# Eight of twelve modulation blocks summed by VectorE instead of TensorE, and gated products kept in PSUM

**Trace summary.** One profiled execution on the slowest core, in us unless ns is written; L12 is line 12 of the kernel. 1 busy time (PEld: TensorE's weight loads), 2 busy tenths in 40 slices (PEclk: granted clock), 3 DMA queues, 4 the chain that ended last, 5 costly groups with the idle time before them and its releaser, 6 DMA issues.

```text
span 1627.7 us, 20128 instructions
## 1 busy us (share of the span) xinstructions
PE 1590.7 (98%) x8043; PEld 1264.7 (78%) x8043; DVE 853.2 (52%) x1206; ACT 607.9 (37%) x972; POOL 648.0 (40%) x289
## 2 busy tenths in 40 slices
PE   7999999999999999999999998999999999999997
PEld 6876766788886877778887786787888888888886
DVE  4547586675133543333445756376687873443424
ACT  6624435564333533222322343454233332222222
POOL 3432223355731433434443345233244344444441
PEclk9999999999999999999999999999999999999999
DMA  6432211243530377763333334221143233333331
GB/s 215 117 91 65 63 55 53 85 123 108 182 112 26 99 252 261 259 204 93 104 97 109 89 89 131 65 65 53 52 157 102 78 104 91 103 92 103 92 102 53
DMA packets 272176, 178.83 MB, mean 110 GB/s; under 512 B 8385, under 2 KB 250275, under 8 KB 271828
## 3 DMA queue, kind: packets, MB, share of 16 engines
q1 hardware_dynamic: 267692, 168.14, 34.3%
q10 hardware_dynamic: 3832, 7.29, 1.2%
q0 software_dynamic: 560, 2.12, 0.4%
HBM read 171.73 MB, written 5.79 MB: 109 GB/s over the span
## 4 chain that ended last, share of the span: by engine, by line
PE 91%; DVE 4%; ACT 2%; issue 1%; DMA 1%; SPq 0%; ACTq 0%; DVEq 0%
PE ps L1159 56%; PE ps L1171 12%; PE ps L1185 5%; PE ps L1303 3%; PE ps L1308 2%; PE ps L1317 1%; PE ps L1530 1%; PE ps L1474 1%; PE ps L1249 1%; DVE cL L2314 1%; PE ps L1455 1%; PE ps L1367 1%; PE ps L1341 1%; PE ps L1353 1%; PE ps L1390 1%
## 5 line engine op out<-in xcount | busy, mean ns | idle before, releaser
L604 POOL TENSOR_TENSOR WL<-raw,WH 128x1024 fp32r<-128x1024 f32 (+2 forms) x272 | 631.7, 2325 | 942.5 <-ACT WH L640 942.1
L640 ACT ACTIVATE WH<-raw 128x1024 fp32r<-128x1024 f32 (+2 forms) x272 | 276.0, 1015 | 767.7 <-PE ps L1159 579.9
L1159 PE MATMUL ps<-hH,WH 128*128 128x512 f32 x704 | 178.8, 396 | 7.4 <-DVE cL L2314 4.6
L1159 PE MATMUL ps<-hL,WH 128*128 128x512 f32 x704 | 174.9, 391 | 0.0
L1159 PE MATMUL ps<-hH,WL 128*128 128x512 f32 x704 | 173.8, 389 | 0.0
L1159 PEld LDWEIGHTS ps<-hH,WH 128*128 128x128 f32 x704 | 132.1, 190 | 40.8 <-issue 9.0
L1159 PEld LDWEIGHTS ps<-hL,WH 128*128 128x128 f32 x704 | 132.9, 189 | 28.2
L1159 PEld LDWEIGHTS ps<-hH,WL 128*128 128x128 f32 x704 | 132.1, 188 | 27.5
L1171 PE MATMUL ps<-hH,WH 128*128 128x512 f32 x328 | 136.9, 417 | 0.1
L1171 PE MATMUL ps<-hH,WL 128*128 128x512 f32 x328 | 128.7, 392 | 0.0
L1171 PE MATMUL ps<-hL,WH 128*128 128x512 f32 x328 | 128.2, 391 | 0.0
(11 more groups left out here) (520 smaller groups left out, 2638.4 us busy)
## 6 DMA issues: line engine op xcount, KB each, us to landing
raw<-in_w_in_dram SPq DMA_DIRECT2D x64, 512.0 KB, 3.7
raw<-in_w_mlp_dram SPq DMA_DIRECT2D x64, 512.0 KB, 3.8
ada_w<-in_w_ada_dram SPq DMA_DIRECT2D x48, 512.0 KB, 5.0
raw<-in_w_gate_up_dram SPq DMA_DIRECT2D x44, 512.0 KB, 5.7
raw<-in_w_out_dram SPq DMA_DIRECT2D x16, 512.0 KB, 3.7
raw<-in_w_ckv_dram SPq DMA_DIRECT2D x16, 512.0 KB, 3.9
raw<-in_w_down_dram SPq DMA_DIRECT2D x16, 448.0 KB, 3.5
raw<-in_w_cq_dram SPq DMA_DIRECT2D x8, 512.0 KB, 4.6
```

The lines of the kernel that those rows point to most:

```text
L604: pool.tensor_tensor(WL[un.slot][:, 0:s_.kt, 0:n], raw[un.slot][:, 0:s_.kt, 0:n], WH[un.slot][:, 0:s_.kt, 0:n].bitcast(F32), ALU.subtract) ...
L640: act.activation(WH[un.slot][:, 0:s_.kt, 0:n], raw[un.slot][:, 0:s_.kt, 0:n], ACT.Copy).then_inc(high_done, 1)
L1159: ins = pe.matmul(dst, w[un.slot][:, q, 0:m], a[:, q, :], start=(k == 0), stop=(k == 3 * kt - 1))
```

**Old kernel.**

| | us |
|---|---|
| median of 3 runs | 1629.48 (1629.09 to 1629.55) |
| the profiled execution | 1629.46 |
| its span | 1627.7 |
| TensorE busy | 1590.7 (98%) |
| VectorE busy | 853.2 (52%) |
| ScalarE busy | 607.9 (37%) |
| GpSimd busy | 648.0 (40%) |
| mean granted TensorE clock | 0.994 of full speed |

**Computes.**

```python
def swiglu(h, w_gate_up, w_down):
    g, u = jnp.split(h @ w_gate_up, 2, axis=-1)          # 1024 -> 2 x 2816
    return (jax.nn.silu(g) * u) @ w_down
...
x = x + swiglu(rmsnorm(x, norm_ffn_g), w_gate_up, w_down)      # end of the first block
...
mod = jax.nn.silu(c) @ w_ada + b_ada                     # c: 1 x 1024, w_ada: 1024 x 6144
mod_c = jax.nn.silu(c_ctx) @ w_ada + b_ada
sh1, sc1, g1, sh2, sc2, g2 = jnp.split(mod, 6)
csh1, csc1, ... = jnp.split(mod_c, 6)                    # only the first two parts are used
h_lat = rms_norm(x, norm_mix) * (1 + sc1) + sh1
h_ctx = rms_norm(ctx, norm_mix) * (1 + csc1) + csh1
```

**Modification.** Each block gets a kind. Four (blocks 0 to 3, whose columns are used for `mod` and `mod_c`) stay with TensorE ("p"), eight (4 to 11, used for `mod` only) go to VectorE ("v"). They are loaded in the order of the table `ADA`. For a "v" block VectorE multiplies each of the eight 128 x 512 tiles of the block by its column of silu(c), one scalar per partition, and adds to what stands in bank 6; the last step writes the sum to SBUF (`ada_sum`). That leaves 128 partial sums for each of 512 columns. When four blocks are ready TensorE adds their partitions: four matmuls with a column of ones as weights, each into one row of bank 5. The table `ADA_USES` says after which unit TensorE uses what: the blocks after units 7, 13, 19, 25, the sums after units 16 and 28. Three of the eight steps of load n stand at the end of pair n+1, five behind the gate product of pair n+2.

The products of the gated stage stay in the up unit's bank: the scaled up half, the product and the residue's source are all that bank, `tmp[3]` is not used, and `bank_free` for the up unit is raised after the residue. SyncE waits before load b for load b-2 to be used, by TensorE or by VectorE.

```diff
-ADA_PARTS = 12
+ADA = (("v", 4), ("v", 5), ("p", 0), ("v", 6), ("v", 7), ("p", 1), ("v", 8), ("v", 9), ("p", 2), ("v", 10), ("v", 11), ("p", 3))
+ADA_USES = (("p", 2, 7), ("p", 5, 13), ("s", 0, 16), ("p", 8, 19), ("p", 11, 25), ("s", 1, 28))
...
-        def ada_after(i):
-            return i % 2 == 1 and 0 <= (i - 3) // 2 < ADA_PARTS
+        def ada_taken(n):
+
+            if ADA[n][0] == "v":
+                return ada_v, sum(kind == "v" for kind, _ in ADA[:n + 1])
+            return ada_done, [use[:2] for use in ADA_USES].index(("p", n)) + 1
...
                     if b < 2:
                         sp.wait_ge(unit_done, first_u("gu"))
                     else:
-                        sp.wait_ge(ada_done, b - 1)
+                        sp.wait_ge(*ada_taken(b - 2))
...
                     act.wait_ge(prod_ok, i // 2 + 1)
-                    act.activation(fH[:, i // 2, :], tmp[3][:], ACT.Copy).then_inc(f_high, 1)
+                    act.activation(fH[:, i // 2, :], bank(un.bank), ACT.Copy).then_inc(f_high, 1)
...
-            def ada(b):
-
+            def ada(m):
+
+                kind, b, _ = ADA_USES[m]
+                if m:
+
+                    pe.wait_ge(row_kept, m)
+                if kind == "s":
+                    pe.wait_ge(ada_v, 4 * (b + 1))
+                    for j in range(4):
+                        ins = pe.matmul(ps[32 * j:32 * j + 1, 5, :], ones[:, 0:1], ada_sum[4 * b + j][:],
+                                        start=True, stop=True, skip_group_check=True)
+                    ins.then_inc(ada_done, 1)
+                    return
                 pe.wait_ge(ada_in, 64 * (b + 1))
-                if b:
-
-                    pe.wait_ge(row_kept, b)
...
-                        ins = pe.matmul(ps[:, 5, c * 48 + e * 24:c * 48 + e * 24 + 24], mod_rows[:, 4 * e + 2 * q + c, :], ident[0:24, 0:24],
-                                        start=(q == 0), stop=(q == 1), skip_group_check=True)
+                        pe.matmul(ps[:, 5, c * 16 + e * 8:c * 16 + e * 8 + 8], mod_rows[:, 4 * e + 2 * q + c, :], ident[0:8, 0:8],
+                                  start=(q == 0), stop=(q == 1), skip_group_check=True)
+            pe.transpose(ps[:, 5, 32:64], mod_rows2[:], ident[0:32, 0:32]).then_inc(mod_mm, 1)
...
+            def ada_steps(n, lo, hi):
+
+                if not 0 <= n < len(ADA) or ADA[n][0] != "v":
+                    return
+                if lo == 0:
+                    dve.wait_ge(ada_in, 64 * (n + 1))
...
+                for k in range(lo, hi):
+                    w, c = ada_w[n % 2][:, k, :], cS[:, k, 0:1]
+                    if k == 0:
+                        own.step(dve.tensor_scalar(bank(6), w, c, None, ALU.mult))
+                    elif k < DT - 1:
+                        own.step(dve.scalar_tensor_tensor(bank(6), w, c, bank(6), ALU.mult, ALU.add))
+                    else:
+                        dve.scalar_tensor_tensor(ada_sum[made - 1][:], w, c, bank(6), ALU.mult, ALU.add).then_inc(ada_v, 1)
...
                 dve.tensor_tensor(tmp[p % 3][:], bank(gate_un.bank), r[:], ALU.mult).then_inc(bank_free, 1)
+                ada_steps(p - 2, 3, DT)
                 dve.wait_ge(unit_done, up_un.u + 1)
-                dve.tensor_tensor(tmp[3][:], bank(up_un.bank), r[:], ALU.mult).then_inc(bank_free, 1)
+                own.step(dve.tensor_tensor(bank(up_un.bank), bank(up_un.bank), r[:], ALU.mult))
+                dve.wait_ge(silu_done, p + 1)
+                dve.tensor_tensor(bank(up_un.bank), bank(up_un.bank), tmp[p % 3][:], ALU.mult).then_inc(prod_ok, 1)
...
+                dve.wait_ge(f_high, p + 1)
+                rest(bank(up_un.bank), fH[:, p, :], fL[:, p, :]).then_inc(bank_free, 1)
                 taken(up_un)
-                dve.wait_ge(silu_done, p + 1)
-                dve.tensor_tensor(tmp[3][:], tmp[3][:], tmp[p % 3][:], ALU.mult).then_inc(prod_ok, 1)
-                dve.wait_ge(f_high, p + 1)
-                rest(tmp[3][:], fH[:, p, :], fL[:, p, :]).then_inc(res["gu"], 1)
-                dve.wait_ge(res["gu"], p + 1)
+                if p == 1:
+                    dve.wait_ge(stat_r, stat_no["ctx"] + 1)
+                ada_steps(p - 1, 0, 3)
```

More of the change, by code:

```diff
@@ L187, in build @@
         bias_t = z("bias_t", 80, [P, B_HEADS, S])
-        rows = [z(f"rows{i}", kb, [P, 256]) for i, kb in enumerate((93, 89))]
-        mod_rows = hz("mod_rows", 0, [24, 8, P])
+        rows = z("rows", 89, [P, S])
+        mod_rows = hz("mod_rows", 0, [8, 8, P])
+        mod_rows2 = hz("mod_rows2", 4, [32, P])
+        ada_sum = ([z(f"ada_sum{i}", 66 + 2 * i, [P, S]) for i in range(3)] + [ada_part]
+                   + [z("ada_sum4", 91, [P, S]), z("ada_sum5", 93, [P, S]), acc, ada_part])
         ada_w = [z(f"ada_w{i}", kb, [P, DT, S]) for i, kb in enumerate((28, 72))]
@@ L428, in build @@
         ada_in = sem("ada_in")
-        row_out = [sem(f"row_out{i}") for i in range(2)]
+        row_out, ada_v = sem("row_out"), sem("ada_v")
         scored, maxed, exped, normed, turned, kept, pv_done = (
@@ L546, in load @@
                     sp.dma_start(dst, s_.source(un.i)).then_inc(slab_in[un.slot], 16)
-                    if s_.name == "gu" and 0 <= un.i - SLOTS < 2 * ADA_PARTS:
+                    if s_.name == "gu" and 0 <= un.i - SLOTS < 2 * len(ADA):
                         load_ada((un.i - SLOTS) // 2, (un.i - SLOTS) % 2)
@@ L875, in _, with keep_rows @@
             side_root("ctx", 10)
-            def keep_rows(b):
-                if b >= 2:
-                    act.wait_ge(row_out[b % 2], 16 * (b // 2))
-                act.wait_ge(ada_done, b + 1)
-                act.activation(rows[b % 2][:], bank(5, 256), ACT.Copy).then_inc(row_kept, 1)
-                act.wait_ge(row_kept, b + 1)
-                act.dma_start(mod_dram[:, b * 256:(b + 1) * 256], rows[b % 2][:]).then_inc(row_out[b % 2], 16)
+            def keep_rows(m):
+                kind, n, _ = ADA_USES[m]
+                if m:
+                    act.wait_ge(row_out, 16 * m)
+                act.wait_ge(ada_done, m + 1)
+                if kind == "p":
+                    block = ADA[n][1]
+                    act.activation(rows[:, 0:256], bank(5, 256), ACT.Copy).then_inc(row_kept, 1)
+                    act.wait_ge(row_kept, m + 1)
+                    act.dma_start(mod_dram[:, block * 256:(block + 1) * 256], rows[:, 0:256]).then_inc(row_out, 16)
+                else:
+                    act.activation(rows[:], bank(5), ACT.Copy).then_inc(row_kept, 1)
+                    act.wait_ge(row_kept, m + 1)
+                    act.dma_start(mod2_dram[4 * n:4 * n + 4, :],
+                                  rows[0:97:32, :]).then_inc(row_out, 16)
             for i in range(2 * FT):
@@ L894, in _ @@
                     act.wait_ge(prod_ok, i // 2 + 1)
[L895 removed]
+                    act.activation(fH[:, i // 2, :], bank(un.bank), ACT.Copy).then_inc(f_high, 1)
                 if i == 3:
                     side_keep("ctx", rc)
[L898 to L899 removed]
+                for m, use in enumerate(ADA_USES):
+                    if use[2] == i - 1:
+                        keep_rows(m)
                 if i == 30:
@@ L919, in _ @@
                 if i == 4:
-                    for k in range(2):
-                        act.wait_ge(row_out[k], 16 * 6)
+                    act.wait_ge(row_out, 16 * len(ADA_USES))
+                    act.dma_start(mod_rows2[:], mod2_dram[:, :].rearrange("b (m p) -> (b m) p", p=P)).then_inc(mod_in, 16)
                     for q in range(2):
@@ L1570, in _ @@
                     spread(6, 10, 2).then_inc(stat_sum, 1)
-                if ada_after(i):
-                    ada((i - 3) // 2)
-            pe.wait_ge(res["gu"], 15)
+                for m, use in enumerate(ADA_USES):
+                    if use[2] == i:
+                        ada(m)
+            pe.wait_ge(bank_free, at["gu", 29].out + 1)
             for i in range(8):
@@ L2186, in _ @@
             dve.wait_ge(stat_r, stat_no["ffn"] + 1)
+            def ada_steps(n, lo, hi):
[3 more added lines that the diff above has]
+                    dve.wait_ge(ada_in, 64 * (n + 1))
+                made = ada_taken(n)[1]
+                if made == 8 and hi == DT:
+                    dve.wait_ge(ada_done, 3)
+                for k in range(lo, hi):
[4 more added lines that the diff above has]
+                        own.step(dve.scalar_tensor_tensor(bank(6), w, c, bank(6), ALU.mult, ALU.add))
+                    else:
+                        dve.scalar_tensor_tensor(ada_sum[made - 1][:], w, c, bank(6), ALU.mult, ALU.add).then_inc(ada_v, 1)
+            dve.wait_ge(small_ok, SILU_OK)
             for p in range(FT):
```

27 lines of the change are left out of this document (15 added, 12 removed).

**Outcome.** Change in run time: +0.27%.

The changed kernel takes 1633.37 us (median of nine runs, 1629.47 to 1635.74) against 1628.99 us of the kernel before beside it: a ratio of 1.0027, 95% interval 1.0019 to 1.0036. In a second set of eleven runs it took 1631.58 against 1628.40, 1.0021 (1.0012 to 1.0030). So it is slower, by about as much as the bound for no change, 0.2%. The forecast was 1635.0, with 1626 to 1642 as its range. The profiled execution took 1635.74, the longest of its set; its span is 1633.9.

What follows compares the result with a forecast made beforehand. TensorE held 91% of the chain; after the change a ring through SyncE, ScalarE and VectorE was to set the pace. 1629.5 plus 2.4, 1.6, 1.2 and 0.2 gave 1635 us, range 1626 to 1642.

Steps and rivals of the forecast that it cites:

- The base: Whole kernel if nothing else waits: eight blocks leave TensorE, two summing steps and larger transposes come, 1615.7 us.
- The 13.8 us: Gate-and-up stage: time saved ahead of the last block, said to be spent in TensorE's waits.
- The summing step: TensorE adding partitions of VectorE's sums, behind units 16 and 28: 1.23 us a step, 2.5 for both.
- The transposes: Transposes of the modulation on TensorE: from eight products to nine, 0.2 us more.
- The steps on VectorE: Eight 128x512 steps a block at 0.744 to 0.75 us: 6.2 us a block, 50 us in all.
- The ring: Gate-and-up stage: block load, slab, rounding, copy, residue and steps wait on each other through SyncE, ScalarE, VectorE; 16.2 us a round.
- The lateness of the last block: End of the gate-and-up stage: twelfth block landed at 734.6 against 732.25 before, 2.4 us later.
- The clock: TensorE's granted clock falls after a 3.9 us wait behind unit 25, counted once: 1.6 us.
- the 5.4 of the sum: Whole kernel: last block 2.4 later, clock 1.6, second summing step 1.2, transposes 0.2, added to 1629.5 us.
- The ring does not close: Rival for the gate-and-up stage: slabs land early enough that TensorE never waits, 1615.7 us; chance 0.12.
- The clock falls at every wait: Rival: one-microsecond waits behind banks slow units too, dearer steps, a round of 17.5, about 1644 us; chance 0.10.
- about a microsecond shorter: Rival on the ring's round: hand-overs overlap, steps at 0.69, no clock fall, about 1629 +- 3 us; chance 0.24.

Runs made afterwards that it cites:

- kernel with the copy first: Changed kernel with ScalarE's copy of the gated product moved ahead of the slab's rounding: 1613.20 us, ratio 0.9904.
- cut in two places: Changed kernel with ScalarE's copy ahead of the rounding and each half block loaded behind the slab of one unit later: both 1614.54 us; the later load alone 1613.72.
- shortened: Changed kernel with the sixth and seventh of VectorE's eight steps left out of each of its eight blocks: 1621.29 us, ratio 0.9961.
- the first execution: Profiled execution of the unaltered changed kernel in its first set of runs: 1635.74 us.
- second execution: Profiled execution of the changed kernel run again unaltered: 1631.58 us.
- with the products in SBUF: Changed kernel with the gated products put back in an SBUF buffer, the eight blocks staying on VectorE: 1646.56 us, ratio 1.0105.
- the copy first and the products in SBUF: Changed kernel with ScalarE's copy ahead of the rounding and the gated products back in SBUF: 1613.74 us, ratio 0.9910.
- the four executions of the table: Profiled executions of the changed kernel: unaltered 1635.74 and 1631.58 us, matmuls added before blocks behind units 13 and 19 1633.82, before the last block only 1634.86.
- the last wait filled: Changed kernel with eight added matmuls on constants ahead of TensorE's wait for the last block: median 1631.78 us, ratio 1.0019.

**Why the prediction was right, and where it was not.**

**The base** (1615.7 if nothing waits) stood. The kernel with the copy first is that case. Its last block comes 151.07 us after the stage's first unit (564.09 to 715.16), against 166.52 before (565.67 to 732.19): 15.45 less, where 8 x 2.06 less one summing step of 1.23 is 15.25. It runs at 1613.2, lower than 1615.7: its profiled execution began the stage 1.58 us earlier than that of the kernel before, ahead of any edit, and the rest agrees within 0.5 us. (The 13.8 us that the prediction puts ahead of the last block are those of the whole kernel; ahead of it the saving is this 15.25.)

**The summing step** (1.23) was right. From the last block's start to the transposes it was 190.4 us (732.25 to 922.63) and is 191.6, 1.2 more. Between unit 26 and the filter's first step it was 109.03 and is 110.22: 1.19 of these. The transposes take 1.96 instead of 1.89, 0.07 more where 0.2 was put.

**The steps on VectorE** were put at 0.744 to 0.75 us. They take 0.754 (48 of them in PSUM). For 512 elements the Trainium skill, "VectorE: DVE Perf Modes", section on the TRN2 errata, gives 691 ns to an f32 tensor_tensor. Taken over to the steps, it would have made the sum 2.5 us lower, an estimate. The products do take 696 to 700 ns here, but the form with a scalar operand goes on taking more, and the row was the better guide.

**The ring** was right as a mechanism and in size. 16.10 us a round against 16.2; 599.29 against 599.8 for its start; cut in two places, lengthened and shortened, it moved the end as it should. The -13.8 us of the base turned into a loss in it: the first execution's last block comes 171.09 us after the stage's first unit (565.16 to 736.25), 20.0 later than with the copy first, and the forecast had put 19.3 between 1615.7 and 1635. Of the 20.0, the six waits are 13.62; the other 6.4 are for the most part products at the lower clock (the mean granted clock of 560 to 735 is 0.96, and 4% of 175 is 7.0, an estimate).

**The lateness of the last block** (2.4) was mis-sized for the profiled execution: 736.25 against 732.25 is 4.0. The issue of one pair of transfers, 2.04 us, and what followed it made one short distance 11.93 instead of 9.4; rounds of 16.10 and the earlier start took 1.1 of that back. In the other unaltered execution that distance is 9.72 and the last block begins at 733.52, 1.3 later than before.

**The clock** (1.6 behind unit 25) was the step that failed. The 3.9 us wait stood ahead of unit 22 in the first execution, where about 1 had been forecast, and only 1.69 us were left behind unit 25, with no fall. The prediction had seen that a fall inside the ring is covered, but it had TensorE run from unit 22 to 25 at full clock; with unit 22 itself at the lower clock the four units took 24.4 us instead of 21.8, TensorE arrived 2.6 us later and the wait shrank. Its list of waits also leaves out the one behind unit 19 (2.58 us, and 2.82 in the second execution), which the ring covers. In the unaltered kernel's second execution: unit 22 starts 9.35 us after the tenth block's issue (9.3 forecast) and the twelfth block has landed 34.8 after it (35.0 forecast), but four units take 23.5 instead of 21.8, and the wait is 1.95. The size of a fall, when it is paid, was right: 1.57.

So the 5.4 of the sum was met by 4.0 + 0 + 1.2 + 0.1 = 5.3 in the profiled execution, with one term 1.6 too small and one 1.6 too large; that they cancel is luck. The medians lie 1.6 and 3.4 us below the forecast. The second execution shows how: no slow issue, last block 1.3 later and not 2.4, and no fall that is paid, so 1.3 + 1.2 + 0.1 = 2.6 over the kernel before, 1632.1, where it took 1631.58. A further 1.0 us of the first execution (1635.74 - 1629.46 = 6.28) lies behind the transposes, and no term of the sum is for it. It is the clock again, here with no wait ahead of it:

```profile
930.00:932.00 2.00, 2.00 (x6) 1.57 (x6) 1.93 (x2) 1.01 (x2) 1.10 (x1) 0.55 0.00 0
```

The 42 matmuls behind the transposes took 11.37 us there, against 9.74 in the kernel before; 0.6 of the 1.6 had come back by 1040. In the second execution the clock held there. Whether the change, which makes the transposes smaller, brings this fall about is not shown.

**The rivals.** "The ring does not close" fell: TensorE waited six times. "The clock falls at every wait" fell too: in the changed kernel it held after waits of 0.71 to 1.95. The second median lies in the band of "about a microsecond shorter" (1626.2 to 1632.7), the first just above it. Of that rival's reasons one held, no paid fall behind unit 25 in either unaltered execution; the steps took 0.754 and the rounds were not shorter.

**What to carry to other kernels.**

Before work is moved to an engine with room, walk its new wait round the queues. When a load is issued later, ask what is queued behind its wait, and whether that work leads back to the engine that ends the wait: a chain through SyncE, ScalarE and VectorE, with VectorE busy for 53% of the span and ScalarE for 37%, cost 20 us here, and exchanging two entries in one queue gave them back, for 1613.2 us against 1628.3 before. What a saving is worth depends on the ring: keeping the products in PSUM was worth 12.7 us inside it, and nothing in the kernel before or with the ring cut. And the cost of a step can hang on what another engine does at that moment: the same residue took 0.69 us or 2.47.

**What the runs showed of the hardware beyond that.**

- **VectorE can be held by GpSimd.** A 128x512 f32 product or residue with both operands in SBUF took 0.69 us by itself. When GpSimd's residue of a slab was under way it took up to 2.47, and each of the 43 residues that met one (22 in the kernel before, 21 with the products in SBUF) ended 0.54 to 0.56 us behind it. With one operand in PSUM it took 0.69 beside GpSimd as well.
- **An issue can be slow.** The first pair of a block's transfers takes SyncE 0.88 us in most places, and 2.04 in one (at 698.47). The second pair took 1.09 to 1.58 in the changed kernel, and 2.75 in one place with the products in SBUF (at 602.36). With slack ahead nobody sees it: with the copy first and the products in SBUF one took 2.38 (at 645.79), and TensorE had no wait. In the ring it goes into the time, as the 11.93 above shows. How much of the spread comes of it is not shown: unaltered, the changed kernel spreads over 1629.2 to 1635.7 us in twenty runs, the kernel with the copy first over 1611.3 to 1613.6 in four, and the kernel before over 1626.9 to 1629.7 in the 23 runs beside the last set.
- **The length of a wait alone did not tell whether the clock fell**: it fell after 2.48 and 2.58 us and held after 2.82, in the same place of the list, one execution to the next. 2.84 us of 128x128 products in the gap, with 2.18 us of waiting behind them, did not hold it. And it fell with no wait, behind the transposes, in two of the four executions of the table (0.55 in the first, 0.50 with the last wait filled).
